# Gate and up products of a decoder layer: issued one at a time, or two at a time with alternating PSUM banks

## The chip, the cores and the metric

The kernel runs on one core of a Trainium2 chip. The metric is the device time of one execution in microseconds (us); the median of three runs of the kernel before is 1754.7 us (1753.98 to 1756.36). All stretches below are in us from the first instruction of the profiled execution.

## What is computed

One decoder layer for a prompt of 1024 tokens and 32 sample tokens, all in float32: a mixer (SSD and windowed attention), cross-attention, and a feed-forward part. The change touches the first half of the last one, the products with `w_gate` and `w_up` (1024 x 2816 each):

```python
    x = x + rmsnorm(c, p['g_x_post'])
    hf = rmsnorm(x, p['g_ffn_pre'])
    f = (jax.nn.silu(hf @ p['w_gate']) * (hf @ p['w_up'])) @ p['w_down']
    x = x + rmsnorm(f, p['g_ffn_post'])
```

## The kernel before

The feed-forward part (`build_ffn`) has a hand-written program for each engine; semaphores order them, and `after(engine, name, n)` waits until event n of a name has happened.

**Panels and products.** Gate and up are worked on in 22 panels of 256 weight columns, even panels p of `w_gate`, odd ones of `w_up`. Each panel is a product of 1024 tokens x 1024 with 1024 x 256, cut into 2 x 2 blocks and done by a Strassen-Winograd scheme with seven block products instead of eight. A block product (`product`) is 512 tokens x 512 x 128 columns: four k-tiles, and each in three passes, since both operands are split into a high and a low fp32r half (high x high, high x low, low x high). That makes 12 matmuls of 128x128 weights against 512 columns, all into one PSUM bank.

**Order and banks.** `PRODUCTS` gives the order P1, P6, P2, P7, P5, P4, P3, and `acc` the banks: P1 and P2 add up in bank 0, P6 and P7 in bank 1, P5 and P3 in bank 2, P4 uses bank 3. For the first four panels (`EARLY`), P1 and P2 are done ahead, in a head phase; the other five follow later. After P4 come the small matmuls of the sample tokens (`sample`, L3210), after P3 their sum (`sample_sum`, L3220).

**Weights.** VectorE forms the sums of weight blocks T1 to T4 (`combine`, L3012 to L3019). For each product ScalarE rounds its weights to the high half (`weight`, L2847) and VectorE takes the low half as the difference (`lo`, L3034), into a ring of four slots; slot n is rewritten only after product n - 4 has ended (`prod_done`). Both do this three or four products ahead.

**Results.** P1 is copied to SBUF by ScalarE (`evict`, L2923, writes t1). VectorE adds t1 to P6 (L3093, writes u2, from bank 1) and, once P7 is added there, t1 to P6 + P7 (L3096, writes u3), then combines these with banks 2 and 3 (L3104, L3107, L3110). P2 may start only when t1 is written, P7 only when u2 is, P3 when VectorE has read P5. Of an even panel ScalarE takes the SiLU, one block from bank 0 (L2937), the other three after P3 (`evict_gate`, L2943 and L2946), in its order behind the next panel's L2923. An odd panel multiplies onto it (L3121, L3114) and is stored to HBM (`a_rows`).

ScalarE and VectorE walk the same sequence with an index s: in turn s, ScalarE does `evict(s - 1)`, perhaps `evict_gate`, then `prepare(s + 3)`; VectorE does `out(s - 1)`, `combine(s + 4)`, `lo(s + 3)`. Each waits in its own order, so a wait holds up all that stands behind it. In the last panel the `split` of stored hidden rows for the down products (L2868, L3053) is mixed into both.

TensorE's loop before is one product per turn:

```python
                product(s)
                p, q = SEQUENCE[s]
                if q == "P4":
                    sample(p)
                elif q == "P3":
                    sample_sum(p)
```

Of the kernel before, what the change touches and what calls it, by code (L numbers as in the profile page):

```python
# [55 lines left out]
def ready(n):  # L56
    return n + 1 + CREDIT
# [2483 lines left out]
EARLY = 4  # L2541
RING = 4
SEQUENCE = [(p, q) for p in range(EARLY) for q in ("P1", "P2")]
SEQUENCE += [(p, q) for p in range(PAIRS) for q in PRODUCTS if p >= EARLY or q not in ("P1", "P2")]
AT = {pq: n for n, pq in enumerate(SEQUENCE)}
NG = len(SEQUENCE)
# [35 lines left out]
def build_ffn(nc, keep, io, F, begun, ident):  # L2582

    ctx = ExitStack()
    with ctx:
# [3 lines left out]
        def sem(name):  # L2589
            return keep.enter_context(nc.semaphore("f_" + name))  # L2590
# [44 lines left out]
        acc = dict(P1=0, P2=0, P6=1, P7=1, P5=2, P3=2, P4=3)  # L2635
# [12 lines left out]
        S = {n: sem(n) for n in names}  # L2648

        def after(eng, name, n):  # L2650

            if n >= 0:
                eng.wait_ge(S[name], n + 1)
# [20 lines left out]
        def head(s, do):  # L2674
            for what, i in HEAD[s]:
                do[what](i)
# [150 lines left out]
        def _(act):  # L2827
# [35 lines left out]
            def split(h, i):  # L2863
                x = PAIRS // 2 * h + i
                (a, _), k = held_at(i)
                act.wait_ge(held_full[x % 3], 16 * (x // 3 + 1))
                after(act, "prod_done", held_free(h, i))
                act.activation(a[:, k], held[:, x % 3], ACT.Copy).then_inc(S["ahi_done"], 1)  # L2868
# [299 lines left out]

        @block.tensor
        def _(pe):  # L3170
            def product(n):

                p, q = SEQUENCE[n]
                early_one = p < EARLY and q in ("P1", "P2")
                b = p if early_one else acc[q]
                if q == "P1" and p >= EARLY:
                    after(pe, "silu1", (p - 1) // 2)
                    after(pe, "am1", (p - 2) // 2)
                elif q == "P2":
                    after(pe, "t1_done", p)  # L3180
                elif q == "P6":
                    after(pe, "out_done", 5 * (p - 1) + 1)
                elif q == "P7":
                    after(pe, "out_done", 5 * p)
                elif q == "P5":
                    after(pe, "out_done", 5 * (p - 1) + 4)
                elif q == "P4":
                    after(pe, "out_done", 5 * (p - 1) + 3)
                elif q == "P3":
                    after(pe, "out_done", 5 * p + 2)  # L3190
                if p == 0 and not early_one:
                    if q in ("P6", "P5", "P4"):
                        after(pe, "first_done", dict(P6=0, P5=1, P4=2)[q])
                    after(pe, "flo_done", 15 + FORM_ORDER.index(FORM_OF[q]))
                after(pe, "lo_done", n)
                f_hi, f_lo = form[FORM_OF[q]]
                opens = q in ("P1", "P6", "P5", "P4")
                for k in range(4):
                    for m, (w, f) in enumerate(((ring_hi, f_hi), (ring_hi, f_lo), (ring_lo, f_hi))):
                        ins = pe.matmul(bank[b][:], w[:, n % RING, k, :], f[:, k, :], start=(opens and k == 0 and m == 0),  # L3200
                                        stop=(k == 3 and m == 2), skip_group_check=True)
                ins.then_inc(S["prod_done"], 1)

            def sample(p):

                after(pe, "xs_done", 0)
                after(pe, "y4_done", p - 1)
                for k in range(KT):
                    c = NS * (k % 4)
                    ins = pe.matmul(y_bank[c:c + NS, 0:256], xs[:, k, :], raw[p % 2][:, k, :], start=(k < 4), stop=(k >= 4), skip_group_check=True)  # L3210
                ins.then_inc(S["smp_done"], 1)

            def sample_sum(p):

                i = p // 2
                after(pe, "stack_done", 3)
                after(pe, "y4_done", p)
                after(pe, *(("as_done", i - 1) if is_gate(p) else ("sgs_done", i)))
                for e in range(2):
                    ins = pe.matmul(s_bank[:, NS * e:NS * e + NS], y4[:, P * e:P * e + P], stack[:], start=True, stop=True, skip_group_check=True)  # L3220
                ins.then_inc(S["st2_done"], 1)
# [66 lines left out]
            for s in range(NG):  # L3288
                if s < 2 * EARLY:
                    head(s, do)  # L3290
                product(s)
                p, q = SEQUENCE[s]
                if q == "P4":
                    sample(p)
                elif q == "P3":
                    sample_sum(p)
# [87 lines left out]
```

## Time and profile before

| | |
|---|---|
| median of three runs | 1754.7 us |
| the profiled execution | 1754.7 us, its span 1753.0 us |
| TensorE busy (matmul) | 1628.2 us, 93% of the span |
| VectorE, ScalarE, GpSimd busy | 970.2, 727.0, 256.0 us |
| granted TensorE clock, mean | 0.971 of full speed |
| gate and up products (L3200) | from 912 to 1424 us |

How to read it: PE is TensorE's matmul stream, PEld its weight loads, DVE VectorE, ACT ScalarE, POOL GpSimd, SP the engine that issues the transfers. Matmuls overlap: a matmul of 512 columns is shown with some 0.40 us, and the next one starts before it ends, so the pace is read from one start to the next. An idle time in brackets is that of the engine just before the instruction, with the instruction that ended it.

### The profile page before, as it was taken

To read this page: it belongs to the slowest core of one execution; us is meant where nothing else is said; L and a number is where in the kernel's file an instruction comes from. 1 tells how busy PE (TensorE), PEld (TensorE's weight loads), DVE (VectorE), ACT (ScalarE), POOL (GpSimd) and SP (SyncE) were. 2 spreads that over 40 slices of the span, in tenths; PEclk is the share of its full clock that TensorE was granted. 3 is DMA by queue.
4 is the path that set the end of the run, shared out by engine and by line. 5 is a ranking of instruction groups with operands and counts; after the bars stand their busy time and mean duration, and the time that the engine had idled before them with its cause. 6 is when DMAs were issued, how large, how long until landed. Compare 5 with 4: busy or idle time off the path is not lost. (4 is left out here: it accounts for less than half of the span.)

```text
span 1753.0 us, 25294 instructions
## 1 busy us (share of the span) xinstructions
PE 1628.2 (93%) x9681; PEld 1372.6 (78%) x9681; DVE 970.2 (55%) x1375; ACT 727.0 (41%) x1419; POOL 256.0 (15%) x331
## 2 busy tenths in 40 slices
PE   7999999998989999999986999999999979997895
PEld 7988888788779889998874777777777757765784
DVE  3578879985546654344378655555555552224323
ACT  4556667764345453333365222222233332224221
POOL 2114325333001212122223000000000000001001
PEclk9999999999989999999998999999999989998998
DMA  6533234235458443534451222222222353245422
GB/s 189 126 109 88 73 109 97 91 103 180 117 152 230 133 120 99 179 121 153 147 176 65 73 73 76 94 83 73 73 72 73 109 177 87 79 150 163 150 87 72
DMA packets 260953, 202.47 MB, mean 115 GB/s; under 512 B 34003, under 2 KB 241983, under 8 KB 259410
## 3 DMA queue, kind: packets, MB, share of 16 engines
q1 hardware_dynamic: 256226, 184.07, 34.9%
q0 software_dynamic: 4608, 16.78, 2.7%
q8 instruction: 78, 1.28, 0.3%
q14 instruction: 41, 0.34, 0.1%
HBM read 175.51 MB, written 26.32 MB: 115 GB/s over the span
## 5 line engine op out<-in xcount | busy, mean ns | idle before, releaser
L980 PE MATMUL bank<-next_hi,panel_hi 128*128 128x384 f32 (+1 forms) x432 | 150.0, 347 | 2.2 <-DVE panel_lo L744 1.3
L3039 DVE TENSOR_TENSOR ring_lo<-f_raw_d,ring_hi 128x512 fp32r<-128x512 f32 (+1 forms) x96 | 61.4, 646 | 158.9 <-ACT ring_hi L2855 158.9
L980 PE MATMUL bank<-next_lo,panel_hi 128*128 128x384 f32 (+1 forms) x432 | 139.8, 324 | 0.0
L980 PE MATMUL bank<-next_hi,panel_lo 128*128 128x384 f32 (+1 forms) x432 | 139.8, 324 | 0.0
L2277 DVE TENSOR_TENSOR panel_lo<-panel_raw,panel_hi 128x1024 fp32r<-128x1024 f32 x62 | 80.9, 1306 | 101.5 <-ACT panel_hi L2168 101.4
L2855 ACT ACTIVATE ring_hi<-f_raw_d 128x512 fp32r<-128x512 f32 (+1 forms) x96 | 56.8, 595 | 158.4 <-PE f_bank L3238 158.4
L2800 POOL TENSOR_SCALAR f_stpost<-f_stpost 128x1 f32<-128x1 f32 x12 | 2.3, 194 | 779.5 <-ACT f_sq_out L2962 772.6
L744 DVE TENSOR_TENSOR panel_lo<-panel_raw,panel_hi 128x1024 fp32r<-128x1024 f32 x65 | 83.7, 1288 | 58.6 <-ACT panel_hi L558 58.4
L2847 ACT ACTIVATE ring_hi<-f_T 128x512 fp32r<-128x512 f32 x88 | 55.5, 632 | 118.7 <-PE f_bank L3200 115.3
L558 ACT ACTIVATE panel_hi<-panel_raw 128x1024 fp32r<-128x1024 f32 x66 | 69.9, 1060 | 68.0 <-PE bank L980 65.2
L2414 PE MATMUL b_bank<-next_hi,panel_hi 128*128 128x384 f32 x256 | 93.4, 365 | 2.3 <-ACT xm L1468 2.3
L980 PEld LDWEIGHTS bank<-next_hi,panel_hi 128*128 128x128 f32 x432 | 82.1, 190 | 12.3 <-issue 8.6
L2414 PE MATMUL b_bank<-b_ophi,panel_hi 128*128 128x288 f32 (+1 forms) x256 | 83.9, 328 | 4.1 <-issue 4.1
L2414 PE MATMUL b_bank<-next_lo,panel_hi 128*128 128x384 f32 x256 | 87.2, 341 | 0.0
L2414 PE MATMUL b_bank<-next_hi,panel_lo 128*128 128x384 f32 x256 | 87.2, 341 | 0.0
L3034 DVE TENSOR_TENSOR ring_lo<-f_T,ring_hi 128x512 fp32r<-128x512 f32 x88 | 60.7, 690 | 43.1 <-ACT ring_hi L2847 41.5
L980 PEld LDWEIGHTS bank<-next_lo,panel_hi 128*128 128x128 f32 x432 | 82.3, 190 | 1.7 <-issue 1.4
L980 PEld LDWEIGHTS bank<-next_hi,panel_lo 128*128 128x128 f32 x432 | 82.0, 190 | 0.0
L3200 PE MATMUL f_bank<-A_hi,ring_hi 128*128 128x512 f32 x176 | 74.1, 421 | 7.9 <-ACT f_t L2923 7.9
L2414 PE MATMUL b_bank<-b_ophi,panel_lo 128*128 128x288 f32 (+1 forms) x256 | 77.9, 304 | 0.0
L2414 PE MATMUL b_bank<-b_oplo,panel_hi 128*128 128x288 f32 (+1 forms) x256 | 77.9, 304 | 0.0
L3200 PE MATMUL f_bank<-A_hi,ring_lo 128*128 128x512 f32 x176 | 71.4, 406 | 0.0
(598 smaller groups left out, 4501.6 us busy)
## 6 DMA issues: line engine op xcount, KB each, us to landing
panel_raw<-w_in SPq DMA_DIRECT2D x108, 256.0 KB, 3.3
f_raw_d<-w_down SPq DMA_DIRECT2D x32, 512.0 KB, 3.9
panel_raw<-w_xq SPq DMA_DIRECT2D x24, 512.0 KB, 3.9
panel_raw<-w_xo SPq DMA_DIRECT2D x24, 512.0 KB, 4.1
f_raw<-w_gate SPq DMA_DIRECT2D x11, 1024.0 KB, 5.3
f_raw<-w_up SPq DMA_DIRECT2D x11, 1024.0 KB
a_rows<-f_sg SPq DMA_DIRECT2D x11, 1024.0 KB, 3.9
f_held<-a_rows SPq DMA_DIRECT2D x22, 512.0 KB, 5.2
```

The lines of the kernel that those rows point to most:

```text
L558: act.activation(weights(w_hi, h_hi, n), raw[:, s3], ACT.Copy).then_inc(S["hi_done"], 1)
L744: dve.tensor_tensor(weights(w_lo, h_lo, n), raw[:, s3], weights(w_hi, h_hi, n).bitcast(F32), ALU.subtract)\
L980: mm_ = pe.matmul(bank[s2][:, 0:w], a[:, s2, k, :], b[:, k, 0:w], start=(k == 0 and m == 0), stop=(k == KT - 1 and m == 2))
L2277: dve.tensor_tensor(w_lo[:, (n + 1) % 2], raw[:, (n + 1) % NRAW], w_hi[:, (n + 1) % 2].bitcast(F32), ALU.subtract).then_inc(S["lo_done"], 1)
L2414: ins = pe.matmul(bank[n % 2][:, 0:w], a[:, (n + 1) % 2, k, :], b[sl][:, k, 0:w], start=(k == 0 and m == 0), stop=(k == KT - 1 and m == 2))
L2800: pool.tensor_scalar(a[:, 1:2], a[:, 0:1], 1.0 / D, EPS, ALU.mult, ALU.add).then_inc(S[kind + "ms"], 1)
L2847: act.activation(ring_hi[:, n % RING], src, ACT.Copy).then_inc(S["hi_done"], 1)
L2855: act.activation(ring_hi[:, n % RING, 0:kt], raw_d[g % 4][:, kt * (c % 2):kt * (c % 2) + kt], ACT.Copy).then_inc(S["hi_done"], 1)
L3034: dve.tensor_tensor(ring_lo[:, s], src, ring_hi[:, s].bitcast(F32), ALU.subtract).then_inc(S["lo_done"], 1)
L3039: dve.tensor_tensor(ring_lo[:, s, 0:kt], raw_d[u // 2 % 4][:, kt * (c % 2):kt * (c % 2) + kt], ring_hi[:, s, 0:kt].bitcast(F32), ALU.subtr ...
L3200: ins = pe.matmul(bank[b][:], w[:, n % RING, k, :], f[:, k, :], start=(opens and k == 0 and m == 0), stop=(k == 3 and m == 2), skip_group_ ...
```

## The change

`product` is cut in two, `ready` (all waits) and `passes` (the 12 matmuls, as a generator). `two_products(n)` makes the waits of products n and n + 1, then issues their matmuls in turns. The loop uses it for the couples P1 with P6, P2 with P7 and P5 with P4; P3 stays single, and in the first four panels, where P1 and P2 were done ahead, only P5 with P4 is a couple. The programs of the other engines are as before, instruction by instruction.

```diff
-            def product(n):
+            def ready(n):
...
                 after(pe, "lo_done", n)
+            def passes(n):
+
+                p, q = SEQUENCE[n]
+                b = p if p < EARLY and q in ("P1", "P2") else acc[q]
                 f_hi, f_lo = form[FORM_OF[q]]
                 opens = q in ("P1", "P6", "P5", "P4")
                 for k in range(4):
                     for m, (w, f) in enumerate(((ring_hi, f_hi), (ring_hi, f_lo), (ring_lo, f_hi))):
                         ins = pe.matmul(bank[b][:], w[:, n % RING, k, :], f[:, k, :], start=(opens and k == 0 and m == 0),
                                         stop=(k == 3 and m == 2), skip_group_check=True)
-                ins.then_inc(S["prod_done"], 1)
+                        if k == 3 and m == 2:
+                            ins.then_inc(S["prod_done"], 1)
+                        yield
+
+            def product(n):
+
+                ready(n)
+                for _ in passes(n):
+                    pass
+
+            def two_products(n):
+
+                ready(n)
+                ready(n + 1)
+                for _ in zip(passes(n), passes(n + 1)):
+                    pass
...
-                product(s)
                 p, q = SEQUENCE[s]
+                if s >= 2 * EARLY and q in ("P6", "P7", "P4") and SEQUENCE[s - 1] == (p, dict(P6="P1", P7="P2", P4="P5")[q]):
+                    two_products(s - 1)
+                elif s < 2 * EARLY or s + 1 == NG or SEQUENCE[s + 1] not in ((p, "P6"), (p, "P7"), (p, "P4")) or q == "P6":
+                    product(s)
```

What it does to TensorE's order, in the fifth panel (p = 4), where P1 and P6 end and P2 and P7 begin. A is the first block row's half for P1 and P2, S2 the tokens' form for P6, S3 that for P7. Before, the last matmuls of P1 and the first of P6, then the last of P6 and the first of P2:

```order
L3200 MATMUL f_bank0<-A_lo_6774,ring_hi_6775 128x512
L3200 MATMUL f_bank0<-A_hi_6773,ring_lo_6776 128x512
L3200 MATMUL f_bank1<-f_S2hi_11328,ring_hi_6775 128x512
...
L3200 MATMUL f_bank1<-f_S2hi_11328,ring_lo_6776 128x512
L3200 MATMUL f_bank0<-A_hi_6773,ring_hi_6775 128x512
```

Between the end of P1 and the first matmul of P2 stand the 12 matmuls of P6. The same place in the changed kernel:

```order
L3203 MATMUL f_bank0<-A_lo_6774,ring_hi_6775 128x512
L3203 MATMUL f_bank1<-f_S2lo_11329,ring_hi_6775 128x512
L3203 MATMUL f_bank0<-A_hi_6773,ring_lo_6776 128x512
L3203 MATMUL f_bank1<-f_S2hi_11328,ring_lo_6776 128x512
L3203 MATMUL f_bank0<-A_hi_6773,ring_hi_6775 128x512
L3203 MATMUL f_bank1<-f_S3hi_11330,ring_hi_6775 128x512
```

Between the end of P1 and the first matmul of P2 now stands one matmul, the last of P6, and P7 begins right behind P2.

VectorE at the same place, the same rows in both kernels: its sum T4, the low half of P5's weights (from T1), u2, the low half of P4's weights (from T4), that of P3's, u3.

```order
L3019 TENSOR_TENSOR f_T4_11358<-f_T2_11356,f_raw0_11351 128x512
L3034 TENSOR_TENSOR ring_lo_6776<-f_T1_11355,ring_hi_6775 128x512
L3093 TENSOR_TENSOR f_u2_11353<-f_t1_11347,f_bank1 128x512
L3034 TENSOR_TENSOR ring_lo_6776<-f_T4_11358,ring_hi_6775 128x512
L3034 TENSOR_TENSOR ring_lo_6776<-f_raw0_11351,ring_hi_6775 128x512
L3096 TENSOR_TENSOR f_u3_11354<-f_t1_11347,f_bank1 128x512
```

Nothing moved here: the low half of P5's weights stands ahead of u2, as before.

## Rows read from the trace of the kernel before

**Rows 1.** The page: busy time of TensorE, and the chain by line

```profile
PE 1628.2 (93%) x9681; PEld 1372.6 (78%) x9681; DVE 970.2 (55%) x1375; ACT 727.0 (41%) x1419; POOL 256.0 (15%) x331
...
PE f_bank L3200 23%; PE f_bank L3238 8%; PE f_pair L3210 1%; DMA f_held<-a_rows 1%; PE f_bank L3251 1%; PE f_pair L3220 0%; DMA y_prompt<-f_xrow 0%; POOL f_stpost L2803 0%; DMA f_xrow<-x_rows 0%; DVE A_lo L3053 0%; DVE f_S1lo L3082 0%; POOL f_s L2815 0%; PE f_pair L3257 0%; DVE f_u L3093 0%; POOL f_stpre L2803 0%
```

**Rows 2.** 980 to 1395 us: busy by engine, granted clock; TensorE's waits (us, times, longest)

```profile
980.00:1395.00 415.00, 412.66 (x2023) 320.48 (x2021) 232.76 (x345) 119.09 (x203) 0.00 (x0) 1.00 0.24 83
...
PE f_bank L3200 <- DVE f_u L3093: 2.3, 3, 0.8
```

**Rows 3.** Order of time, TensorE: start, length; P7's last, P5's first, P4's last

```profile
1150.40 0.40 PE L3200 MATMUL f_bank<-f_S3hi,ring_lo 128*128 128x512 f32 x1
...
1150.64 0.40 PE L3200 MATMUL f_bank<-f_S1hi,ring_hi 128*128 128x512 f32 x1
...
1156.03 0.40 PE L3200 MATMUL f_bank<-f_A22hi,ring_lo 128*128 128x512 f32 x1
```

**Rows 4.** Order of time, TensorE, L980: the first and last of 28 matmuls

```profile
299.75 0.30 PE L980 MATMUL bank<-next_hi,panel_lo 128*128 128x288 f32 x1
...
303.30 0.29 PE L980 MATMUL bank<-next_hi,panel_lo 128*128 128x288 f32 x1
```

**Rows 5.** Order of time, second panel: u2 on VectorE, the first two of P7

```profile
985.74 0.69 DVE L3093 TENSOR_TENSOR f_u<-f_t,f_bank 128x512 f32<-128x512 f32 x1 [1.80 <-PE f_bank L3200]
...
986.48 0.50 PE L3200 MATMUL f_bank<-f_S3hi,ring_hi 128*128 128x512 f32 x1 [0.78 <-DVE f_u L3093]
986.82 0.39 PE L3200 MATMUL f_bank<-f_S3lo,ring_hi 128*128 128x512 f32 x1
```

**Rows 6.** Order of time, panel 4: P1's last; ScalarE; VectorE's half for P5

```profile
1035.40 0.39 PE L3200 MATMUL f_bank<-A_hi,ring_lo 128*128 128x512 f32 x1
...
1035.83 0.60 ACT L2923 ACTIVATE f_t<-f_bank 128x512 f32<-128x512 f32 x1 [2.53 <-PE f_bank L3200]
1036.33 0.62 ACT L2847 ACTIVATE ring_hi<-f_T 128x512 fp32r<-128x512 f32 x1
...
1036.98 0.69 DVE L3034 TENSOR_TENSOR ring_lo<-f_T,ring_hi 128x512 fp32r<-128x512 f32 x1 [0.50 <-ACT ring_hi L2847]
```

**Rows 7.** Order of time, panel 5: P1's last; the SiLU; VectorE's half, u2

```profile
1056.71 0.39 PE L3200 MATMUL f_bank<-A_hi,ring_lo 128*128 128x512 f32 x1
...
1057.64 1.48 ACT L2943 ACTIVATE f_sg<-f_sg 128x1536 f32<-128x1536 f32 x1
...
1059.78 0.69 DVE L3034 TENSOR_TENSOR ring_lo<-f_T,ring_hi 128x512 fp32r<-128x512 f32 x1 [3.85 <-ACT ring_hi L2847]
1060.39 0.68 DVE L3093 TENSOR_TENSOR f_u<-f_t,f_bank 128x512 f32<-128x512 f32 x1
```

**Rows 8.** Two idle times of TensorE, and the clock after (stretches as in rows 2)

```profile
939.03 0.50 PE L3200 MATMUL f_bank<-A_hi,ring_hi 128*128 128x512 f32 x1 [2.56 <-ACT f_t L2923]
...
939.00:942.00 3.00, 2.97 (x12) 2.19 (x13) 2.56 (x4) 1.63 (x4) 1.00 (x2) 1.00 0.00 0
...
1623.43 0.50 PE L3238 MATMUL f_bank<-f_S3hi,ring_hi 128*128 128x512 f32 x1 [3.18 <-DVE ring_lo L3039]
...
1627.88 0.40 PE L3238 MATMUL f_bank<-f_S1hi,ring_hi 128*128 128x512 f32 x1
...
1623.80:1627.00 3.20, 3.20 (x10) 2.50 (x9) 1.23 (x2) 0.00 (x0) 0.00 (x0) 0.55 0.74 234
```

**Rows 9.** Order of time, last panel, TensorE: P2's first, P7's first

```profile
1400.77 0.39 PE L3200 MATMUL f_bank<-A_hi,ring_hi 128*128 128x512 f32 x1
...
1404.76 0.51 PE L3200 MATMUL f_bank<-f_S3hi,ring_hi 128*128 128x512 f32 x1 [1.01 <-DVE f_u L3093]
```

**Rows 10.** Order of time, TensorE, panel 5: P4's last, P3's first

```profile
1070.77 0.40 PE L3200 MATMUL f_bank<-f_A22hi,ring_lo 128*128 128x512 f32 x1
...
1072.10 0.50 PE L3200 MATMUL f_bank<-f_S4hi,ring_hi 128*128 128x512 f32 x1
```

More of the change, by code:

```diff
@@ L3170, in _ @@
         def _(pe):
-            def product(n):
+            def ready(n):
                 p, q = SEQUENCE[n]
                 early_one = p < EARLY and q in ("P1", "P2")
-                b = p if early_one else acc[q]
                 if q == "P1" and p >= EARLY:
```

## Prediction

> **What bounds the kernel now.** I read the page first, then the waits of TensorE, then the order in time around single products. TensorE is busy for 1628.2 of the 1753.0 us of the span, and the chain of work that ended last goes mostly through its matmuls, those of L3200 with the largest share of any line [rows 1]. In the stretch from 980 to 1395 us, which holds nearly all the products that the change touches, TensorE is busy for 412.66 of 415.00 us at a granted clock of 1.00, and its list of waits there has one entry, 2.3 us in all [rows 2]. So the stage runs at the pace at which matmuls follow each other, and VectorE and ScalarE (232.76 and 119.09 us busy) work in its shadow. Two things can move the time: a shorter step from matmul to matmul, or a wait that the new order opens.
>
> **The step from matmul to matmul.** From the last matmul of a P7 at 1150.40 to the last of the following P4 at 1156.03 there are 24 steps, 12 of P5 and 12 of P4, through two changes of bank: 5.63 us, 0.2346 us each. The step over the change of bank itself, from 1150.40 to 1150.64, is 0.24 [rows 3]. So a matmul that goes to another bank than the one before it follows no sooner. Is part of the step a fixed cost of writing the same bank again? The 288-column matmuls of L980 take 27 steps from 299.75 to 303.30, 0.1315 us each [rows 4]. Per column that is 0.457 ns, and at 512 columns 0.458 ns. A straight line through both leaves a fixed part of -1 ns. I find nothing that alternation could remove, and take 0 for it.
>
> The bounds: 512 columns at the 2.4 GHz level last 213.3 ns, so at best 21.3 ns a matmul are to be had. The change alternates 58 couples of products (three for each of the 18 panels from the fifth on, and P5 with P4 in the first four), 58 x 24 = 1392 matmuls, so the best is -29.6 us. The row of one change of bank is good to 10 ns, which allows at most 1392 x 10 ns = +13.9 us on the other side.
>
> The Trainium skill (TensorE: Matmul & The Clock Gate, Back-to-back issue gap) gives a warm step of N/2.4 + 2.5 ns, which is 215.8 ns at 512 columns. The rows show 234.6. Were the difference due to the bank and gone by alternation, the sum would be better by an estimated 1392 x 18.8 ns = 26 us. The proportional step at 288 columns speaks against it.
>
> **The wait that the new order opens.** P2 adds onto P1 in bank 0, P7 onto P6 in bank 1. So P2 waits until ScalarE has copied P1 out (L2923), and P7 until VectorE has added that copy to P6 (L3093, called u2 here). Before, P6 ran for 12 matmuls while P1 was copied, and P2 for 12 while u2 was made. Now P1 and P6 end within one step of each other, and both waits stand ahead of the next couple. Nothing is left for TensorE to do meanwhile. P5 and P4, which use other banks, come later in its order.
>
> The queues of the two other engines are unchanged, and they put more than the copy and u2 in that path. ScalarE copies P1, then rounds the first half of P5's weights (L2847); that waits for P1 too, whose ring slot it takes. VectorE's order has P5's other half (L3034) ahead of u2. In every odd panel ScalarE has in addition the SiLU of three blocks (L2943, 1.48 us) and a small one (L2946) between copy and rounding.
>
> What a restart costs is in the rows of a panel among the first four, where P7 already waits for u2: u2 starts at 985.74, lasts 0.69, P7 starts at 986.48, 0.05 later; and the first step after it is 0.34 instead of 0.2346, 0.10 more [rows 5].
>
> *Even panels* (nine, 4 to 20). P1's last matmul starts at 1035.40, the copy at 1035.83, the rounding at 1036.33, VectorE's half at 1036.98 [rows 6]. u2 would follow 0.61 later, as it does at 1059.78 to 1060.39 [rows 7], so at 1037.59; it ends at 1038.28, and TensorE starts at 1038.33, 2.93 after P1's last start. Without a wait P1's last is followed by P6's last and then by P2, two steps or 0.47. The wait is 2.46, with the restart 2.56 us. 9 x 2.56 = 23.0 us.
>
> *Odd panels* (eight, 5 to 19). P1's last starts at 1056.71, the SiLU at 1057.64, VectorE's half only at 1059.78, u2 at 1060.39 for 0.68 [rows 7]. TensorE would start at 1061.12, 4.41 after 1056.71: a wait of 3.94.
>
> **The clock after the wait.** In odd panels TensorE would be idle from about 1057.34 (P6's last, one step after 1056.71, plus its 0.40) to 1061.12, 3.78 us; in even ones 2.29 us. The rows have both kinds. After 2.56 us of idling at 939.03 the next 3 us ran at a granted clock of 1.00. After 3.18 us at 1623.43 the clock fell: from 1623.80 to 1627.00 it was granted 0.55, mostly the 1.2 GHz level, and 12 steps to 1627.88 took 4.45 us instead of 2.82 [rows 8]. That is 1.64 more, restart included. So I charge it to odd panels and not to even ones: 8 x (3.94 + 1.64) = 44.6 us. Bounds: never, 8 x 1.54 = 12.3 less; in even panels also, 9 x 1.54 = 13.9 more.
>
> **The last panel** (21) has VectorE's and ScalarE's splits of stored hidden rows in the same queues; already before, P7 waits for u2 until 1404.76 while P2 had started at 1400.77 [rows 9]. P1 ends 11 steps later by the interleaving, 2.58 us; P2 then starts with P7, and is up to 4.0 us later still. Part of that is lost time already, since the splits also wait for loads: 2.6 to 6.6 us, I take 4.0.
>
> **Edits at nothing.** In couples P5 with P4 banks 2 and 3 and both ring slots are free before they start: VectorE's half for P4 stands right behind u2, and P2 with P7 lasts 24 steps, 5.6 us. P3 needs bank 2 back from VectorE's 0.69 us: P5 now ends one step before P4, so before the 1070.77 + 0.40 of the row, and the small matmuls of the sample lie between, until P3's start at 1072.10 [rows 10]. With 0.69, the length of u2, and 0.10 for the hand-overs after 1071.0 this is done by 1071.8. If that cover were gone, 0.9 us per panel, 20 in all. P1 with P6 of the next panel find their halves ready during P3's 12 steps, and the weight loads come a panel ahead. In the first four panels P6 and P7 stay single.
>
> **Sum.** 23.0 + 44.6 + 4.0 + 0 = 71.6 us. The profiled execution took 1754.7 us, 1.7 more than its span, and is the median of the three runs as well. 1754.7 + 71.6 = **1826 us**. A run of this kernel is told from no change by about 0.2%, 3.5 us.
>
> **Rivals.**
> - *Even panels lose the clock too.* 2.56 us of idling did not do it, but it is one row, and 2.29 is near. 1826 + 13.9 = 1840 us.
> - *Alternation shortens the step to the columns alone.* The steps at one bank and over a change, and at 288 columns, speak against it [rows 3, 4]. The waits stay, so 1826 - 29.6 = 1797 us: still slower.
> - *The clock wavers throughout, from changing banks at every matmul.* Half of the couples' matmuls at 0.427 us, 512 columns at 1.2 GHz (0.19 more): 696 x 0.19 = +132, 1958 us. Before, two changes of bank a couple of us apart left the clock at 1.00 [rows 2, 3]. The Trainium skill (TensorE: Matmul & The Clock Gate, A second HAM failure mode: psum-queue depth-cycling) describes a kernel whose cycling through banks made the clock oscillate, a rule that speaks against this change; no row here shows it.
> - *Not slower: alternation gains what the waits cost.* The place is the same step of 0.2346 us. It decides from 71.6 / 1392 = 51 ns a matmul, a step of 183 ns, which is less than the columns take at 2.4 GHz. It needs half the waits to vanish as well, by a queue order other than the one shown.
>
> That the change doesn't do what it says is ruled out by the rows of its order: banks 0 and 1 alternate.
>
> **Chances.** The forecast 0.74, the clock lost in even panels 0.12, the shorter step 0.09, the wavering clock 0.02, not slower 0.03. The range goes from the shorter step, 1796, to the even panels' clock with some of the last panel's and P3's bounds, 1848; the two small rivals lie outside, and a mix of unknown bounds may. Faster by over 0.2%: 0.02; within: 0.01; slower: 0.97.
>
> **What would show it.** In the changed profile the waits of TensorE should list u2 (L3093) as releaser in all 18 panels from the fifth on, about 2.3 us of idling in even and 3.8 in odd ones; a granted clock near 0.55 for some 3 us after the odd ones; a step between alternating matmuls of 0.23 to 0.24 us; unchanged waits ahead of P5, P3 and P1. A step of 0.22 or less, a wait ahead of P3, or TensorE released by the copy instead of u2 would each prove one term wrong.

## The result and the profile after

The changed kernel takes **1830.28 us** (median of four runs, 1828.52 to 1831.13) against 1754.34 of the kernel before on the same chip (1753.86 to 1756.36): the ratio is 1.0429, with a 95% interval of 1.0411 to 1.0447, so 76 us more. The profiled execution took 1829.82 us, with a span of 1828.1, 75.1 more than the span before. The forecast was 1826 us, with a range of 1796 to 1848.

From the page: the span, and the busy time by engine. They answer to [rows 1].

```profile
span 1828.1 us, 25295 instructions
...
PE 1646.2 (90%) x9681; PEld 1382.4 (76%) x9681; DVE 963.1 (53%) x1375; ACT 721.3 (39%) x1419; POOL 256.2 (14%) x331
```

TensorE executes the same 9681 matmuls in 18.0 us more busy time, of which some 12 are the lower clock behind the odd gaps (8 x 1.5, below). The other 57 us of the span are idle time of TensorE. Its list of waits in the stretch from 980 to 1470 us (us in all, times, longest) still has one entry:

```profile
PE f_bank L3203 <- DVE f_u L3093: 56.9, 20, 4.0
```

Before, u2 (L3093) held TensorE for 2.3 us there, three times in the first panels [rows 2]; now it is 56.9 us in 20 waits, 17 of them new. Stretches of the changed kernel (columns as in [rows 2]: busy time by engine, then the granted clock):

```profile
980.00:1470.00 490.00, 433.07 (x2050) 331.41 (x2043) 229.53 (x351) 115.96 (x205) 0.00 (x0) 0.97 0.21 71
1042.40:1045.40 3.00, 3.00 (x14) 2.41 (x14) 0.12 (x1) 0.00 (x0) 0.00 (x0) 1.00 0.02 5
1068.00:1071.20 3.20, 3.20 (x9) 2.51 (x8) 0.04 (x1) 0.00 (x0) 0.00 (x0) 0.52 0.00 0
```

980 to 1470 holds the products that 980 to 1395 held before, and the first matmuls of the last panel, with a granted clock of 0.97 where it was 1.00. The two short stretches follow the first even and the first odd gap: 1.00 after the one, 0.52 after the other.

An even panel in order of time, to be read beside [rows 6]: ScalarE's copy of P1 and its rounding, VectorE's half for P5, u2, the first two matmuls of P2 with P7.

```profile
1039.48 0.60 ACT L2923 ACTIVATE f_t<-f_bank 128x512 f32<-128x512 f32 x1 [5.11 <-PE f_bank L3203]
...
1039.97 0.62 ACT L2847 ACTIVATE ring_hi<-f_T 128x512 fp32r<-128x512 f32 x1
...
1040.63 0.69 DVE L3034 TENSOR_TENSOR ring_lo<-f_T,ring_hi 128x512 fp32r<-128x512 f32 x1 [3.09 <-ACT ring_hi L2847]
...
1041.23 0.68 DVE L3093 TENSOR_TENSOR f_u<-f_t,f_bank 128x512 f32<-128x512 f32 x1
...
1042.17 0.47 PE L3203 MATMUL f_bank<-A_hi,ring_hi 128*128 128x512 f32 x1 [2.50 <-DVE f_u L3093]
...
1042.48 0.40 PE L3203 MATMUL f_bank<-f_S3hi,ring_hi 128*128 128x512 f32 x1
```

TensorE idles 2.50 us, and VectorE's u2 releases it. The path ahead of it is the one of the forecast: copy, rounding, half, u2. What was not in it is the last link. u2 ends at 1041.23 + 0.68 = 1041.91, and the first matmul starts at 1042.17, 0.26 later and not 0.05 as in [rows 5].

An odd panel, to be read beside [rows 7]: the SiLU, the half, u2, the first matmul, the third and the fourth, and the first of the next even panel:

```profile
1064.01 1.47 ACT L2943 ACTIVATE f_sg<-f_sg 128x1536 f32<-128x1536 f32 x1
...
1066.15 0.69 DVE L3034 TENSOR_TENSOR ring_lo<-f_T,ring_hi 128x512 fp32r<-128x512 f32 x1 [6.43 <-ACT ring_hi L2847]
...
1066.76 0.68 DVE L3093 TENSOR_TENSOR f_u<-f_t,f_bank 128x512 f32<-128x512 f32 x1
...
1067.70 0.47 PE L3203 MATMUL f_bank<-A_hi,ring_hi 128*128 128x512 f32 x1 [3.99 <-DVE f_u L3093]
...
1068.33 0.63 PE L3203 MATMUL f_bank<-A_lo,ring_hi 128*128 128x512 f32 x1
...
1068.75 0.63 PE L3203 MATMUL f_bank<-f_S3lo,ring_hi 128*128 128x512 f32 x1
...
1093.27 0.47 PE L3203 MATMUL f_bank<-A_hi,ring_hi 128*128 128x512 f32 x1 [2.50 <-DVE f_u L3093]
```

The SiLU (L2943) makes the gap 3.99 us. From the third matmul on the steps are 0.42 (1068.33 to 1068.75). From one even restart (1042.17) to the odd one are 25.53 us, and from there to the next even one 25.57; a panel took 21.31 before (P1's last at 1035.40 and 1056.71 in [rows 6, 7]).

The alternating matmuls, P7's last and P4's last:

```profile
1047.63 0.40 PE L3203 MATMUL f_bank<-f_S3hi,ring_lo 128*128 128x512 f32 x1
...
1053.25 0.40 PE L3203 MATMUL f_bank<-f_A22hi,ring_lo 128*128 128x512 f32 x1
```

24 steps in 1053.25 - 1047.63 = 5.62 us, 0.234 each, as in [rows 3].

The first matmul after the wait in panel 20, then in the last panel, and P3's first there:

```profile
1451.14 0.47 PE L3203 MATMUL f_bank<-A_hi,ring_hi 128*128 128x512 f32 x1 [2.50 <-DVE f_u L3093]
...
1479.28 0.77 PE L3203 MATMUL f_bank<-A_hi,ring_hi 128*128 128x512 f32 x1 [6.60 <-DVE f_u L3093]
...
1496.84 0.50 PE L3203 MATMUL f_bank<-f_S4hi,ring_hi 128*128 128x512 f32 x1 [2.71 <-DVE f_uc L3104]
```

In the last panel the gap is 6.60 us, and TensorE idles 2.71 us ahead of P3 there.

### The profile page after: what moved, and what is told of

It reads as the page before. It is cut to its first block, busy times and chain, and to the rows that moved or that the text cites. A ratio compares the mean times of both kernels' runs of the same rounds, so it can differ in the third digit from the quotient of the medians.

```text
span 1828.1 us, 25295 instructions
## 1 busy us (share of the span) xinstructions
PE 1646.2 (90%) x9681; PEld 1382.4 (76%) x9681; DVE 963.1 (53%) x1375; ACT 721.3 (39%) x1419; POOL 256.2 (14%) x331
## 4 chain that ended last, share of the span: by engine, by line
issue 47%; POOL 1%; DVE 1%; DMA 1%; ACT 0%; POOLq 0%; SPq 0%; DVEq 0%; ACTq 0%
DMA y_prompt<-f_xrow 0%; POOL f_stpost L2803 0%; POOL f_s L2815 0%; DMA f_xrow<-x_rows 0%; POOL f_s L2810 0%; POOL f_stpre L2803 0%; DVE f_scaled L3136 0%; DVE f_xrow L3140 0%; DVE f_S1lo L3082 0%; POOL f_stpre L2800 0%; POOL f_stpost L2800 0%; DVE f_A22lo L3082 0%; DVE f_tmp L3059 0%; ACT ring_hi L2847 0%; ACT f_junk L2876 0%
## 5 line engine op out<-in xcount | busy, mean ns | idle before, releaser
L980 PE MATMUL bank<-next_hi,panel_hi 128*128 128x384 f32 (+1 forms) x432 | 150.2, 348 | 2.1 <-DVE panel_lo L744 1.3
L980 PE MATMUL bank<-next_lo,panel_hi 128*128 128x384 f32 (+1 forms) x432 | 140.0, 324 | 0.0
L980 PE MATMUL bank<-next_hi,panel_lo 128*128 128x384 f32 (+1 forms) x432 | 139.9, 324 | 0.0
L3034 DVE TENSOR_TENSOR ring_lo<-f_T,ring_hi 128x512 fp32r<-128x512 f32 x88 | 60.6, 689 | 86.7 <-ACT ring_hi L2847 85.7
L3203 PEld LDWEIGHTS f_bank<-A_hi,ring_hi 128*128 128x128 f32 x176 | 36.0, 205 | 83.8 <-issue 68.5
L980 PEld LDWEIGHTS bank<-next_hi,panel_hi 128*128 128x128 f32 x432 | 82.3, 191 | 12.3 <-issue 8.6
L980 PEld LDWEIGHTS bank<-next_lo,panel_hi 128*128 128x128 f32 x432 | 82.4, 191 | 1.7 <-issue 1.4
L980 PEld LDWEIGHTS bank<-next_hi,panel_lo 128*128 128x128 f32 x432 | 82.1, 190 | 0.0
```

Of the source, the lines that this page charges most:

```text
L980: mm_ = pe.matmul(bank[s2][:, 0:w], a[:, s2, k, :], b[:, k, 0:w], start=(k == 0 and m == 0), stop=(k == KT - 1 and m == 2))
L3034: dve.tensor_tensor(ring_lo[:, s], src, ring_hi[:, s].bitcast(F32), ALU.subtract).then_inc(S["lo_done"], 1)
```

## The experiments

All are built from the changed kernel. The gap below always means TensorE's idle time ahead of P2 and P7, panels 4 to 20; the restart is the first matmul after it. A panel's period is the time from one restart to the next, 21.31 us before.

### Alternation where nothing waits

```diff
-                if s >= 2 * EARLY and q in ("P6", "P7", "P4") and SEQUENCE[s - 1] == (p, dict(P6="P1", P7="P2", P4="P5")[q]):
+                if s >= 2 * EARLY and q == "P4":
                     two_products(s - 1)
-                elif s < 2 * EARLY or s + 1 == NG or SEQUENCE[s + 1] not in ((p, "P6"), (p, "P7"), (p, "P4")) or q == "P6":
+                elif s < 2 * EARLY or q != "P5":
                     product(s)
```

> Only P5 with P4 are issued two at a time (22 couples, 528 matmuls that alternate between banks 2 and 3); P1, P6, P2, P7 one at a time as before, so no wait for u2 is opened. Theory (alternation is worth nothing, the waits are all): 1754.3 us within 2 us, step between matmuls 0.2346 us, no new wait of TensorE. Rival A (alternation shortens the step to the 213.3 ns of the columns): 528 x 21.3 ns = 11 us less, 1743 us. Rival B (alternation itself costs; the 76 us of the change spread over its 1392 matmuls are 55 ns each): 528 x 55 ns = 29 us more, 1783 us.

Measured: 1755.1 us, ratio 1.0004 (0.9991 to 1.0017). The stretch of the products by engine, its one entry in TensorE's waits, and the first and last of 24 alternating matmuls:

```profile
980.00:1395.00 415.00, 412.66 (x2032) 320.02 (x2025) 230.86 (x348) 119.58 (x204) 0.00 (x0) 1.00 0.24 82
...
PE f_bank L3203 <- DVE f_u L3093: 2.3, 3, 0.8
```

```profile
1045.52 0.40 PE L3203 MATMUL f_bank<-f_S1hi,ring_hi 128*128 128x512 f32 x1
...
1050.90 0.40 PE L3203 MATMUL f_bank<-f_A22hi,ring_lo 128*128 128x512 f32 x1
```

TensorE's busy time, clock and wait are those of [rows 2], to the digit; 23 steps from 1045.52 to 1050.90 are 0.234 us each. So the change of bank gains nothing at a matmul and costs nothing. 528 alternating matmuls in an interval of 1754.09 x (-0.0009 to 0.0017), -1.6 to +3.0 us, leave -3 to +6 ns for each.

### The waits without the alternation

```diff
-                for _ in zip(passes(n), passes(n + 1)):
-                    pass
+                for m in (n, n + 1):
+                    for _ in passes(m):
+                        pass
```

> The waits of both products of a couple stand ahead as in the change, but the matmuls go one product after the other, so nothing alternates and P1 ends 12 steps before P6. Theory: the copy of P1, P5's rounding and its low half are then done while P6 runs, and only u2 (0.69 us) and the hand-over remain: P6's last start + 0.40 + 0.04 + 0.69 + 0.26, less the normal step 0.23, with the restart 1.23 us in each of nine even panels; in eight odd ones u2 starts 0.86 after P6's last start (rows of before), 1.65 us; the last panel some 3 us: 11.1 + 13.2 + 3 = 27 us, 1781 us, and the clock at 1.00 after each wait. Rival (the loss is due to the alternation of banks and not to the waits): 1754 us.

Measured: 1776.84 us, ratio 1.0127 (1.0106 to 1.0148). An even and an odd panel: u2, then the restart.

```profile
1038.84 0.69 DVE L3093 TENSOR_TENSOR f_u<-f_t,f_bank 128x512 f32<-128x512 f32 x1 [0.97 <-PE f_bank L3203]
...
1039.78 0.47 PE L3203 MATMUL f_bank<-A_hi,ring_hi 128*128 128x512 f32 x1 [0.98 <-DVE f_u L3093]
...
1061.79 0.68 DVE L3093 TENSOR_TENSOR f_u<-f_t,f_bank 128x512 f32<-128x512 f32 x1
...
1062.73 0.47 PE L3203 MATMUL f_bank<-A_hi,ring_hi 128*128 128x512 f32 x1 [1.41 <-DVE f_u L3093]
```

Two waits ahead of each couple cost 22.3 us (0.0127 x 1754.09) with not one matmul alternating. P1 now ends 12 matmuls before P6, so the copy is done in time, and what is left of the path is u2 with the hand-over, 0.98 us, and in odd panels 0.43 more, by which the half that the SiLU delays holds u2 up: 1.41. The clock stays at 1.00. The time is 4 us less than expected.

### Each couple alone

P1 with P6 only, then P2 with P7 only:

```diff
-                if s >= 2 * EARLY and q in ("P6", "P7", "P4") and SEQUENCE[s - 1] == (p, dict(P6="P1", P7="P2", P4="P5")[q]):
+                if s >= 2 * EARLY and q == "P6" and SEQUENCE[s - 1] == (p, "P1"):
                     two_products(s - 1)
-                elif s < 2 * EARLY or s + 1 == NG or SEQUENCE[s + 1] not in ((p, "P6"), (p, "P7"), (p, "P4")) or q == "P6":
+                elif s < 2 * EARLY or q != "P1":
                     product(s)
```

(P7 and P2 in the place of P6 and P1 for the second.)

> Only P1 with P6 is a couple; P2, P7, P5 and P4 stand alone as before. Theory: the loss of the changed kernel is what the order leaves uncovered. P2 now waits for the copy of P1 alone (L2923), which starts 0.43 us after P1's last matmul and lasts 0.60: 0.6 to 0.8 us of wait and restart in each panel. P2's 12 matmuls, 2.8 us, then cover u2 in even panels; in odd ones u2 ends 4.35 us after P1's last start and P7 is due at about 4.1: 0.25 more, with a restart 0.4. 9 x 0.8 + 8 x 1.2 = 17 us, with about 2 in the last panel 19: 1773 us. The gaps are below 1 us and the clock stays at 1.00. Rivals: the alternation at the end of P1 and P6 is what costs, whatever comes next: 1790 or more; or the whole loss lies in P2 with P7: 1754.

Measured: 1773.01 us, ratio 1.0109 (1.0084 to 1.0134). The restart of P2 in panel 5, of P7 in panel 5, of P2 in panel 7:

```profile
1062.30 0.50 PE L3203 MATMUL f_bank<-A_hi,ring_hi 128*128 128x512 f32 x1 [0.46 <-ACT f_t L2923]
...
1065.63 0.51 PE L3203 MATMUL f_bank<-f_S3hi,ring_hi 128*128 128x512 f32 x1 [0.27 <-DVE f_u L3093]
...
1106.86 0.50 PE L3203 MATMUL f_bank<-A_hi,ring_hi 128*128 128x512 f32 x1 [0.46 <-ACT f_t L2923]
```

P2 waits for the copy alone (L2923), 0.46 us in each panel, P7 in the odd panels briefly for u2. Two panels take 1106.86 - 1062.30 = 44.56 us, 1.94 more than before.

> Only P2 with P7 is a couple; P1, P6, P5 and P4 stand alone as before. Theory: P6's 12 matmuls cover the copy of P1, as in the experiment where only the waits stood ahead (1776.8 us): u2 waits for P6's last matmul, TensorE for u2, about 1.0 us idle in even and 1.4 in odd panels, clock 1.00. The alternation itself is worth nothing, so the time is that of the waits alone, 1777 us. With the experiment on P1 and P6 (19 us expected) the two couples apart cost 41 us, against 76 together: the rest comes only when both stand in a row. Rival: alternation gains where it does not wait: 1771 or less; or costs: 1783 or more.

Measured: 1780.42 us, ratio 1.0155 (1.0128 to 1.0181). The restarts of panels 4 and 20 (0.98 in the even panels, 1.41 in the odd ones):

```profile
1038.54 0.47 PE L3203 MATMUL f_bank<-A_hi,ring_hi 128*128 128x512 f32 x1 [0.98 <-DVE f_u L3093]
...
1402.27 0.47 PE L3203 MATMUL f_bank<-A_hi,ring_hi 128*128 128x512 f32 x1 [0.98 <-DVE f_u L3093]
```

The gaps are those of the waits alone, and so is the period, 363.73 / 16 = 22.73 us; two panels take 2.85 more than before. The 3.6 us by which this kernel is slower than the waits alone are not in these panels: from the restart of panel 4 to that of the last panel the one takes 389.28 us, the other 389.37, and the intervals of the two ratios overlap. So alternating between banks 0 and 1 costs nothing either. Together in a row the two couples take 51.10 for two panels, 8.48 more. 8.48 - 2.85 - 1.94 = 3.69 us appear only when both stand there: 1.5 is the clock (below); the other 2.2 I put down to the path from P1's end, which P6 or P2 covers as long as one of them stands apart.

### The path that the gap is made of

VectorE, u2 ahead of P5's low half from panel 4 on, in its loop:

```diff
-                if s <= NG:
+                if s <= NG and not ahead(s - 1):
                     out(s - 1)
...
+                if ahead(s):
+                    out(s)
                 if s < NG:
                     lo(s + 3)
```

with `ahead = lambda n: n < NG and SEQUENCE[n][0] >= EARLY and SEQUENCE[n][1] == "P6"`.

> The change, with one edit on VectorE: from the fifth panel on u2 stands ahead of the low half of P5's weights. Theory (the wait is made longer by the queue order): u2 starts 0.04 us after the copy of P1 ends, in odd panels too, since the SiLU now stands behind: idle time of TensorE 1.4 us in every panel instead of 2.50 and 3.99, no fall of the clock; 1.64 us a panel, 17 x 1.64 = 28 us, with the last panel and some 1 us elsewhere 31 us: 1785 us. Rival (TensorE waits for the copy and u2 as such, whatever stands ahead of them): 1830 us.

Measured: 1783.24 us, ratio 1.0168 (1.015 to 1.0187). u2, then the restarts of panels 4, 5 and 21:

```profile
1038.28 0.69 DVE L3093 TENSOR_TENSOR f_u<-f_t,f_bank 128x512 f32<-128x512 f32 x1 [2.62 <-PE f_bank L3206]
...
1039.22 0.47 PE L3206 MATMUL f_bank<-A_hi,ring_hi 128*128 128x512 f32 x1 [1.44 <-DVE f_u L3093]
...
1062.18 0.47 PE L3206 MATMUL f_bank<-A_hi,ring_hi 128*128 128x512 f32 x1 [1.44 <-DVE f_u L3093]
...
1429.78 0.47 PE L3206 MATMUL f_bank<-A_hi,ring_hi 128*128 128x512 f32 x1 [1.44 <-DVE f_u L3093]
```

The gap is 1.44 us in even and odd panels alike, and the clock stays at 1.00. Taken out of the path, the rounding and the half give back 47 of the 76 us, some 12 of them by the clock of the odd panels, and the SiLU, which delayed only them, no longer shows.

### The SiLU out of the path, and the clock

ScalarE's three-block SiLU behind its rounding:

```diff
+                if s < NG:
+                    prepare(s + 3)
                 p, q = SEQUENCE[s - 2]
                 if q == "P3" and is_gate(p):
                     evict_gate(p)
-                if s < NG:
-                    prepare(s + 3)
```

> The change, with one edit on ScalarE: the SiLU of the three blocks and the small one stand behind the rounding of P5's weights. Theory: odd panels become like even ones, idle time 2.5 us everywhere, the granted clock 1.00 after each; 17 x 2.73 = 46 us, with the last panel 49 to 50: 1804 us, 26 us less than the change (8 x 1.49 of waiting, 8 x 1.53 of clock, 1 to 2 in the last panel). Rival (the clock falls because of the couples, not because of the longer idle time): only the waiting goes, 12 to 14 us less, 1817 us.

Measured: 1819.02 us, ratio 1.0373 (1.0353 to 1.0393), 15 us above the theory. The restart of panel 13 with its seventh and eighth matmuls; that of panel 14.

```profile
1258.65 0.47 PE L3203 MATMUL f_bank<-A_hi,ring_hi 128*128 128x512 f32 x1 [2.50 <-DVE f_u L3093]
...
1260.15 0.63 PE L3203 MATMUL f_bank<-A_hi,ring_hi 128*128 128x512 f32 x1
...
1260.58 0.63 PE L3203 MATMUL f_bank<-f_S3hi,ring_hi 128*128 128x512 f32 x1
...
1284.22 0.77 PE L3203 MATMUL f_bank<-A_hi,ring_hi 128*128 128x512 f32 x1 [2.50 <-DVE f_u L3093]
```

The mechanism held for the waits: the gap is 2.50 us in every panel from 4 to 20. My rule for the clock didn't. In eleven of these 17 panels (4 to 12, 15 and 18) it stayed at its upper level, as in the even panels of the changed kernel. In panels 13, 16 and 19 the steps rose to 0.43 from the seventh matmul on, and panels 14, 17 and 20 began slow. A clean period is 24.04 us; that of panel 13 was 25.57 (1258.65 to 1284.22), and that of panel 14, until 1309.69, 25.47. So the odd panels saved 8 x 1.49 = 11.9 us of waiting, and of 8 x 1.53 us of clock six panels took 9 back.

So a gap of the same 2.50 us sometimes costs the clock and sometimes not. I ran this kernel and the changed one once more:

> The kernel of the experiment with the SiLU behind, once more. There all gaps ahead of P2 with P7 were 2.50 us from panel 4 to 20, and the clock fell in panels 13, 16 and 19 (slow steps from the sixth step on) and at the start of panels 14, 17 and 20, and in no other. Theory: a gap of 2.50 us costs clock by where in time it falls, and each execution stands otherwise in time: the same gaps, slow steps in other panels or from another step on, 1815 to 1822 us. Rival: something in the program at those panels (a transfer, a queue) makes them slow: panels 13, 14, 16, 17, 19 and 20 again, from the same steps on.

Measured: 1814.18 us in one run (1751.6 of the kernel before beside it). The restarts of panels 13 and 14:

```profile
1255.49 0.47 PE L3203 MATMUL f_bank<-A_hi,ring_hi 128*128 128x512 f32 x1 [2.50 <-DVE f_u L3093]
...
1281.06 0.77 PE L3203 MATMUL f_bank<-A_hi,ring_hi 128*128 128x512 f32 x1 [2.50 <-DVE f_u L3093]
```

The same six panels, with slow steps from the seventh matmul on again. That is what the rival said.

> The changed kernel once more. In its first trace all gaps in odd panels (3.99 us) cost clock, from the second to the fourth step on, and none in even panels (2.50). Theory: the long gaps always cost, from a step on that differs by the execution, the short ones only in some executions; 1827 to 1836 us. Rival: the two kinds of gap differ in the length alone: exactly the eight odd panels and the last again, from the same steps on, and 1829 to 1831 us.

Measured: 1829.17 us in one run. The restart of panel 4; that of panel 16, even as well, and the stretch behind it.

```profile
1039.62 0.47 PE L3203 MATMUL f_bank<-A_hi,ring_hi 128*128 128x512 f32 x1 [2.50 <-DVE f_u L3093]
...
1346.24 0.77 PE L3203 MATMUL f_bank<-A_hi,ring_hi 128*128 128x512 f32 x1 [2.50 <-DVE f_u L3093]
...
1346.20:1349.00 2.80, 2.76 (x7) 2.22 (x8) 0.39 (x1) 0.00 (x0) 0.00 (x0) 0.50 0.00 0
```

Panel 4 began at full pace. But here an even panel with a gap of 2.50 us began slow, at a granted clock of 0.50, which panel 16 of the first trace did not after 2.66 us, and panels 17 and 19 were slow from their first step on. That is what the theory said. The two runs together don't settle it: in these traces the length of a gap decides alone at 3.99 us (8 of 8 odd panels lost the clock in both traces of the changed kernel) and at 1.44 (0 of 18), not at 2.50. The first slow step moved from the second to the fourth over the odd panels of the changed kernel. The Trainium skill (TensorE: Matmul & The Clock Gate, What's actually happening) says that the clock gate's looking runs on by itself and isn't set back at a kernel's start. That movement, and panel 16, fit it; the six equal panels in two executions are no support for it, and no run here shows it directly. What decides at 2.50 us stays open.

### The hand-over

Two ways to shorten the 0.26 us between u2's end and the restart. The u2 wait last in the order of the waits:

```diff
             def two_products(n):
 
+                after(pe, "lo_done", n + 1)
                 ready(n)
-                ready(n + 1)
+                ready(n + 1, lo=False)
```

where `lo=False` leaves out the wait for the low half at the end of `ready`. And P2 without its own wait for t1, which u2's contains, so that a couple makes three waits instead of four (t1, P2's low half, u2, P7's low half):

```diff
                 elif q == "P2":
-                    after(pe, "t1_done", p)
+                    if not couple:
+                        after(pe, "t1_done", p)
...
-                ready(n)
+                ready(n, couple=True)
                 ready(n + 1)
```

> All couples as in the changed kernel; only the order of the waits ahead of a couple differs: the low half of the second product's weights first, u2 last. In the changed kernel TensorE starts 0.26 us after u2's end, in the kernel before 0.05. If the wait that stands behind u2's makes the difference, the hand-over falls by 0.2 us in each of the 18 panels: 3.7 us less than the 1830.3 of the changed kernel, 1826.6 us. Rival: the order of the waits is of no account (it is their number, or weights that were not loaded ahead): 1830 us, hand-over 0.26.

Measured: 1831.19 us, ratio 1.0441 (1.0413 to 1.0469). u2 and the restart of panel 4, the restarts of panel 6 and of the last panel:

```profile
1036.24 0.68 DVE L3093 TENSOR_TENSOR f_u<-f_t,f_bank 128x512 f32<-128x512 f32 x1
...
1037.07 0.48 PE L3204 MATMUL f_bank<-A_hi,ring_hi 128*128 128x512 f32 x1 [2.39 <-DVE f_u L3093]
...
1087.95 0.77 PE L3204 MATMUL f_bank<-A_hi,ring_hi 128*128 128x512 f32 x1 [2.39 <-DVE f_u L3093]
...
1474.82 0.76 PE L3204 MATMUL f_bank<-A_hi,ring_hi 128*128 128x512 f32 x1 [6.49 <-DVE f_u L3093]
```

> All couples as in the changed kernel, but P2 of a couple has no wait of its own for t1 (u2 is made from t1, so the wait for u2 contains it). The first matmul of the couple then waits for two events instead of three, as P7 does in the kernel before. If the number of waits makes the hand-over 0.26 us instead of 0.05, it falls by 0.2 us in each of the 18 panels: 1826.6 us. Rival: it is not the number: 1830 us, hand-over 0.26. Either way the idle time before the couple stays over 2.2 us in even and 3.7 in odd panels, since u2 still sets it.

Measured: 1833.65 us, ratio 1.0454 (1.0424 to 1.0483). u2 and the restart of panel 4, the restarts of panel 8 and of the last panel:

```profile
1037.98 0.68 DVE L3093 TENSOR_TENSOR f_u<-f_t,f_bank 128x512 f32<-128x512 f32 x1
...
1038.76 0.47 PE L3204 MATMUL f_bank<-A_hi,ring_hi 128*128 128x512 f32 x1 [2.35 <-DVE ring_lo L3034]
...
1140.31 0.77 PE L3204 MATMUL f_bank<-A_hi,ring_hi 128*128 128x512 f32 x1 [2.35 <-DVE ring_lo L3034]
...
1475.58 0.77 PE L3204 MATMUL f_bank<-A_hi,ring_hi 128*128 128x512 f32 x1 [6.44 <-issue]
```

In the second the profile names a low half (L3034) as releaser, and none ("issue") in the last panel; but the low halves of P2 and P7 had long been written, the last by 1033.54, and what ended last before the restart of panel 4 is u2. The hand-over fell to 1037.07 - 1036.92 = 0.15 us by the order and to 1038.76 - 1038.66 = 0.10 by the number, so both are part of it, and neither reaches 0.05. The time didn't fall. Two even panels of each trace now began slow (of the shown ones panels 6 and 8, 0.77 us for the first matmul), at about 1.4 us each, against 17 x 0.11 = 1.9 or 17 x 0.16 = 2.7 gained. From the restart of panel 4 to that of the last panel the two took 1474.82 - 1037.07 = 437.75 and 1475.58 - 1038.76 = 436.82 us, the changed kernel 1479.28 - 1042.17 = 437.11, so no gain shows there. Whether the even panels lost the clock by the edit is not shown, since one did without it in the second trace of the changed kernel; the spread of the runs, 1826 to 1837 us, is wider than the effect.

## Why the prediction was right, point by point

**The direction and its cause.** Right. The loss is waiting that the order leaves uncovered: without one alternating matmul the two waits cost 22 us, with 528 alternating matmuls and no new wait nothing is lost.

**Alternation at 0.** Right. The step stayed at 0.234 us, and alternation where nothing waits gave 1.0004. The rival of 1797 us, a step of the columns alone, falls: neither one bank nor two came below 234 ns. The Trainium skill (TensorE: Matmul & The Clock Gate, Back-to-back issue gap) gives N/2.4 + 2.5 ns, 215.8 ns at 512 columns; the streams here did not reach it, and the measurement decides. The rival of 1958 us falls as well: the clock stayed at 1.00 while banks 2 and 3 alternated, and in the changed kernel it fell only behind gaps. The Trainium skill (TensorE: Matmul & The Clock Gate, A second HAM failure mode: psum-queue depth-cycling) tells of a clock that goes back and forth where TensorE idles briefly between groups of matmuls, in a kernel that cycles through banks. Here the idling brought the clock down (0.52 behind the first odd gap), the change of bank did not.

**Even panels, 2.56 us each; odd panels, 3.94 and 1.64.** The path was right, link by link, the size short by 0.18 us each. From the restart of panel 4 to that of panel 20, 1451.14 - 1042.17 = 408.97 us for 16 panels, 25.56 each. Over the 21.31 of before that is 68.0 us; the forecast for the same 16 gaps was 8 x 2.56 + 8 x 5.58 = 65.1. The 2.9 missing are the hand-over: 0.26 where I took the 0.05 of [rows 5], less 0.03 in the first step (0.31 instead of 0.34), sixteen times. [Rows 5] show a P7 that waits behind a P2; a couple has more events to wait for, and the runs on the hand-over show that their number and order matter.

**Idling of 2.3 and 3.8 us, released by u2 in all 18 panels.** Measured 2.50 and 3.99, the same 0.2 more, 6.60 in the last panel, u2 the releaser in each.

**The clock in odd panels, 1.54 us without the restart.** Right here: the odd gaps, with the same 0.18, account for 25.57 - 21.31 - 2.56 - 0.18 = 1.52 us. But my reason, that the length of a gap tells one kind from the other, holds only for the two lengths of the changed kernel in its first trace. The rival that even panels lose the clock too (1840 us) came true in one panel of its second trace, and in six panels of the kernel with 2.50 us everywhere. That the even panels cost nothing in the first trace was in part luck.

**The last panel, 4.0 us.** About right, as a balance: 75.1 us of span less 68.0 leave 7.1. Panel 4's own gap is 2.7 of it, and 1.1 lie ahead of panel 4, whose P1 starts at 1033.82 instead of 1032.75. For the last panel and all behind it 3.3 remain. Its restart came 1479.28 - 1451.14 - 21.31 = 6.83 us late, and about half of that was made up further on, where waits of the kernel before became shorter: ahead of P3 from 4.78 us (below) to 2.71, and the first long one of the down products from 5.80 to 4.54. The forecast named that, with 2.6 to 6.6 us as bounds; for 4.0 between them it had no row, and that it came close is partly luck.

```profile
1419.24 0.77 PE L3200 MATMUL f_bank<-f_S4hi,ring_hi 128*128 128x512 f32 x1 [4.78 <-DVE f_uc L3104]
```

**No new waits ahead of P5, P3 and P1.** Right in the panels to 20: the stretch has u2 as its only entry. In the last panel P3 waits 2.71 us; before, it waited 4.78.

**The sum.** 71.6 forecast, 76 measured (75.1 by the spans). Of the difference some 3 us lie in the hand-over, 17 x 0.18, and 1 ahead of panel 4. That 1 can't be put down to the change: panel 4's restart alone lies at 1042.17 us in one trace of the changed kernel and at 1039.62 in the other.

## What to carry to other kernels

Ask first what a new order stops covering. P6's and P2's matmuls were the cover of an eviction chain over two engines; paired, both products of a couple end together and nothing is left to run, so the whole chain, with whatever stands in those engines' queues, became visible 18 times. And measure an expected gain where it can't wait: the couple P5 with P4 alone told that there was nothing to be had, for the price of one condition.

## What was not expected

- The same idle time of 2.50 us ahead of the same matmuls cost about 1.5 us of clock in some panels and none in others, within one execution. So a gap that is a little shorter need not bring time: with the hand-over 0.11 to 0.16 us shorter, the time from the restart of panel 4 to that of panel 21 did not fall (437.75 and 436.82 us against 437.11).
- How long TensorE takes to start after the event it waits for is not one number: 0.05 us for P7 before the change, 0.26 for a couple, 0.15 with u2's wait last, 0.10 with one wait fewer.
